# VectorE writes the low part of the next weights before the mixer's steps instead of after them

**Profiler page.** The page is one execution under the profiler, slowest core; times in us unless marked ns, Lnnn a source line. Parts: engine busy times, 40 slices in busy tenths (PEclk is TensorE's granted clock), DMA queues, the critical chain, the costliest instruction groups (busy, mean ns, idle before and its releaser), DMA issues.

```text
span 2985.6 us, 46708 instructions
## 1 busy us (share of the span) xinstructions
PE 2811.6 (94%) x18508; PEld 2648.6 (89%) x18508; DVE 1808.8 (61%) x2959; ACT 1426.9 (48%) x2328; POOL 515.0 (17%) x487
## 2 busy tenths in 40 slices
PE   8999898998887999999999999999988799999898
PEld 6999798987677998999999999988876799889898
DVE  3544578766586553465446656887665765536665
ACT  4433355565344563454335445646642465534443
POOL 1000242222023320020002001622110332101000
PEclk9999899998997999999999999999988799999899
DMA  4333243443531343233334553344343234333454
GB/s 168 122 127 120 93 138 117 152 148 103 164 107 59 119 148 127 93 127 128 127 121 149 184 177 131 130 138 146 133 146 94 78 107 142 135 102 127 143 184 161
DMA packets 107705, 389.32 MB, mean 130 GB/s; under 512 B 19776, under 2 KB 42176, under 8 KB 76768
## 3 DMA queue, kind: packets, MB, share of 16 engines
q1 hardware_dynamic: 106448, 383.65, 37.9%
q10 hardware_dynamic: 1040, 2.69, 0.2%
HBM read 376.10 MB, written 10.19 MB: 129 GB/s over the span
## 4 chain that ended last, share of the span: by engine, by line
PE 78%; DVE 12%; ACT 4%; issue 3%; POOL 2%; DMA 2%; SPq 0%; DVEq 0%; POOLq 0%; ACTq 0%
PE ps L1694 23%; PE ps L1695 21%; PE ps L1696 21%; DVE wr L309 2%; POOL proj_a L1231 2%; PE ps L904 1%; PE ps L1041 1%; DVE x L444 1%; DMA free_a<-in_ic 1%; PE ps L816 1%; ACT wr L302 1%; DVE hr_a L450 1%; DVE shared L1387 1%; DVE shared L1379 1%; PE ps L1027 1%
## 5 line engine op out<-in xcount | busy, mean ns | idle before, releaser
L302 ACT ACTIVATE wr<-stage 128x1024 fp32r<-128x1024 f32 (+1 forms) x668 | 693.1, 1038 | 1260.4 <-PE ps L1696 1230.5
L309 DVE TENSOR_TENSOR wr<-stage,wr 128x1024 fp32r<-128x1024 f32 (+1 forms) x668 | 829.1, 1241 | 160.8 <-ACT wr L302 156.2
L1694 PE MATMUL ps<-hr_a,wr 128*128 128x384 f32 x1904 | 664.4, 349 | 39.0 <-DVE hr_a L450 26.7
L1695 PE MATMUL ps<-hr_a,wr 128*128 128x384 f32 x1904 | 646.2, 339 | 0.0
L1696 PE MATMUL ps<-hr_a,wr 128*128 128x384 f32 x1904 | 645.3, 339 | 0.0
L1694 PE MATMUL ps<-hr_b,wr 128*128 128x256 f32 x1904 | 565.9, 297 | 20.5 <-DVE hr_b L450 16.0
L1695 PE MATMUL ps<-hr_b,wr 128*128 128x256 f32 x1904 | 547.9, 288 | 0.0
L1696 PE MATMUL ps<-hr_b,wr 128*128 128x256 f32 x1904 | 547.2, 287 | 0.0
L1694 PEld LDWEIGHTS ps<-hr_a,wr 128*128 128x128 f32 x1904 | 363.7, 191 | 61.1 <-DVE hr_a L450 25.5
L1694 PEld LDWEIGHTS ps<-hr_b,wr 128*128 128x128 f32 x1904 | 374.7, 197 | 37.2 <-issue 16.4
L1695 PEld LDWEIGHTS ps<-hr_b,wr 128*128 128x128 f32 x1904 | 375.5, 197 | 2.4 <-issue 1.9
(11 more groups left out here) (335 smaller groups left out, 3875.6 us busy)
## 6 DMA issues: line engine op xcount, KB each, us to landing
stage<-in_wgu SPq DMA_DIRECT2D x176, 1024.0 KB, 4.9
stage<-in_wd SPq DMA_DIRECT2D x128, 512.0 KB, 4.2
stage<-in_w_in SPq DMA_DIRECT2D x48, 1024.0 KB, 4.9
stage<-in_wd SPq DMA_DIRECT2D x64, 384.0 KB, 3.6
stage<-in_w_out SPq DMA_DIRECT2D x16, 1024.0 KB, 4.8
free_a<-in_ic SPq DMA_DIRECT2D x16, 256.0 KB, 5.8
free_b<-bias_table SPq DMA_DIRECT2D x16, 256.0 KB, 4.9
free_b<-in_kc SPq DMA_DIRECT2D x16, 256.0 KB, 4.5
```

What stands on the lines that cost most here:

```text
L302: act.activation(split_of(b, 0), raw_of(b), ACT.Copy).then_inc(w_hi, 1)
L309: dve.tensor_tensor(split_of(b, 1), raw_of(b), split_of(b, 0).bitcast(F32), ALU.subtract).then_inc(w_lo, 1)
L1694: pe.matmul(out, hi[:, k], v[:, 0, k], start=(k == 0), stop=False)
L1695: pe.matmul(out, hi[:, k], v[:, 1, k], start=False, stop=False)
```

**Starting point.**

| what | value |
|---|---|
| median of three runs | 2992.09 us |
| the profiled execution: its own time; its span | 2987.37 us; 2985.6 us |
| TensorE matmul busy | 2811.6 us (94%) |
| VectorE busy | 1808.8 us (61%) |
| ScalarE busy | 1426.9 us (48%) |
| GpSimd busy | 515.0 us (17%) |
| low part on VectorE (L309), 668 times | 829.1 us, 1241 ns each |
| high part on ScalarE (L302), 668 times | 693.1 us, 1038 ns each |
| VectorE's idle time before L309 | 160.8 us, of it 156.2 us put down to L302 |

**Task.**

```python
def half_ffn(x, norms, w_gu, w_down):
    h = rms_norm(x, norms[0])
    g, u = jnp.split(h @ w_gu, 2, axis=-1)
    return x + 0.5 * rms_norm((jax.nn.silu(g) * u) @ w_down, norms[1])

def token_mixer(h, past, w_in, w_out, ...):
    (q_a, k_a, v_a, qi, ki, wi, q_b, f_b, i_b, g_b, glu) = jnp.split(h @ w_in, SPLIT_POINTS, axis=-1)
    ...
    o_a = dsa_prompt(...)              # index scores, top-k of the keys, softmax attention (or dsa_block)
    S_new, o_b = hgrn_prompt(...)      # gated recurrence in chunks of 64 (or hgrn_chunk)
    o_c, buf_new = conformer_conv(glu, buf, conv_w, conv_b, ln_g, ln_b)
    mix = jnp.concatenate([o_a, hgrn_output(o_b, ...), o_c], axis=-1) @ w_out
    ...

def trunk_layer(x, past, ...):
    x = half_ffn(x, norm_ffn1, ffn1_w_gate_up, ffn1_w_down)
    m, st = token_mixer(rms_norm(x, norm_mix[0]), past, w_in, w_out, ...)
    x = x + rms_norm(m, norm_mix[1])
    return half_ffn(x, norm_ffn2, ffn2_w_gate_up, ffn2_w_down), st
```

**Patch.** VectorE issues the low part of block b+3 right behind the eviction of block b and ahead of the ticks beside block b. Its wait, for ScalarE's high part of b+3, moves with it. Nothing else is touched; every instruction is still issued once.

```diff
                         else:
                             dve.tensor_tensor(g.y[:, b.at], g.y[:, b.at], src, ALU.add).then_inc(evac, 1)
+                        split_lo(dve, b.b + 3)
                         for part, tick in ticks_beside(b):
                             part.dve(dve, tick)
-                        split_lo(dve, b.b + 3)
```

**Effect.** The kernel now needs 2.3% more time.

The changed kernel takes 3061.95 us (median of four runs, 3060.44 to 3068.65) against 2995.4 us for the kernel before, run beside it: 1.0231 times as long, 95% interval 1.0211 to 1.0251, or about 67 us more. The profiled execution is the slowest of the four, 3068.65 us, and that of the kernel before, 2987.37 us, was faster than each of its timed runs, so differences between the two profiles add up to 81 us and not to 67.

The account below looks back on a forecast made before the run. The prediction took TensorE, busy for 94% of the span, to bound the kernel. It summed 2992 + 28 (mixer-step waits) - 14 (shorter waits for low part and cache tiles) = 3006 us, between 2982 and 3032.

Parts of the forecast that it names:

- a loss of 28 us at the mixer's steps: TensorE's waits for mixer steps grow: 22 us at recurrence levels, some 6 us at norm and attention steps.
- a gain of 14 us: TensorE's 8.6 us wait for the low part goes; cache-tile transfers start about 1 us earlier in six places.
- The mechanism: In a recurrence level VectorE has two low parts, not one, and waits for the first one's high part: about 1.6 us more.
- the term for the levels: Recurrence levels: about 1.6 us more each, seven such places a layer over both groups, 14 in all, so 22 us.
- the level that the forecast was read from: TensorE's products start after a 2.70 us gap, just as VectorE ends its last step; claimed about 1.6 us more.
- such slack: Most levels have slack for one more low part and earlier stage-tile release removes most waits: about 2970 us; faster, 0.23.
- priced at 6 us together with attention: Norm and attention steps that TensorE also waits for: some 6 us more.

**Why the prediction had the right direction and the wrong size.**

The forecast was 3006 us, slower by 14: a loss of 28 us at the mixer's steps less a gain of 14 us. The kernel became 67 us slower.

**The mechanism was the one forecast.** VectorE works through its steps in order. With the low part moved ahead, a recurrence level's last step on VectorE has two low parts ahead of it and not one, and first waits for ScalarE's high part; TensorE waits for that step before the next level's products. With the changed order at the recurrence levels alone, the kernel took 3034.22 us against 2994.74, 1.35% more: 40 of the 67 us. That is the main cause. In the traces of the kernel before and of the changed kernel, TensorE's waits beside the levels grew by 35 us. The early wait and the moved work share in it alike: beside group A's levels TensorE waited 9.7 us longer in a kernel with the wait alone, 10.2 us longer with the work alone, and 20.6 us longer with both.

**The step that failed: the term for the levels, 14 places at 1.6 us, 22 us. It counted only places where TensorE already waited and put the other levels at nothing.** With the change at the levels alone the term measured 40 us. TensorE had waited at 14 places beside the levels, as many as the forecast counted, and its waits there grew from 30.0 to 47.3 us: 17.3 us more, 1.2 us a place, so this part came out below the term. In the level that the forecast was read from, the wait grew from 2.70 to 3.41 us, by 0.71 and not by 1.6 us: the low part came in front with 1.23 us and a wait of 0.33, much as forecast, but a step that had taken 1.38 us beside a GpSimd instruction took 0.55 us at its new time. What the term lacked are 11 other places where TensorE had not waited; these made it wait 17.6 us. In one of them VectorE's chain from eviction to last step grew from 5.37 to 7.87 us, while TensorE is ready after 5.75 us: 0.38 us of slack turned into a wait of 2.25 us. The forecast named such slack only as what would make the change a gain, and did not hold it against the moved work.

**A second term was left out: TensorE's clock.** A level's 24 products took 1.61 us in a stretch granted the full 2.4 GHz and 2.94 us in one level of a stretch with a mean granted clock of 0.89. Between the two profiled executions the time granted at 1.2 GHz rose from 241.7 to 313.4 us, and the busy time of the same 18508 matmuls by 27.2 us, a third of their difference. The Trainium skill, "TensorE: Matmul & The Clock Gate", section "HAM oscillation — how this bites in real kernels", describes a loop whose waits for DMA make TensorE's next work start at half clock, and prices it at half of the throttled time. By that price the added 71.7 us would cost an estimated 36 us; the 27.2 us measured as busy time are under it and of its size. The two executions are extremes of their kernels, though: by the median granted clock of their runs (0.958 in thirteen before, 0.952 in four after) the time at 1.2 GHz rose by an estimated 43 us, which at 27.2 us for 71.7 makes an estimated 16 of the 67 us, a quarter. Which wait lowers the clock is not shown: the products behind one wait of 2.25 us ran at full clock.

**The norm preparations were priced at 6 us together with attention; they cost 16 us.** With the changed order only there, the kernel took 1.0052 times as long. The forecast gave these steps a price without working it out. What came about is a ring: ScalarE's next high part stands behind its own preparation steps, these wait for VectorE's steps, and those now stand behind a low part that waits for ScalarE's high part. A turn takes 4.27 us beside blocks that take TensorE 2.88 us, and TensorE then waited 10.5 us in one place for ScalarE's last square.

**The gain of 14 us did not come.** TensorE's wait for the low part itself fell from 8.6 to 5.0 us and not to nothing, and its wait for cache tiles from 22.4 to 19.7 us: 6.3 us. With the changed order at all blocks that have neither a level nor a norm preparation beside them, the kernel was 0.15% slower, so that even there no gain is left. TensorE had waited for the low part at 6 places only, since it is written three blocks ahead.

**What stays open.** The three parts (levels 1.35%, preparations 0.52%, the rest 0.15%) add up to 2.0% of the 2.3%; the remainder was not taken apart. Writing one slice ahead and the others behind the steps took 1.0154 times as long, but the split low part took VectorE 940 us in all and not 829, so the total tells nothing certain of the wait's share.

**What to carry to other kernels.**

In an engine's program order, put first what another engine waits for next, and last what has blocks of slack; work that is needed three blocks later may well come last. Before moving an operation forward, add its wait to its own time, hold the sum against the slack of every step that it passes, also of those for which nobody waits yet, and look for a ring in which the engine that it waits for stands in turn behind those steps. Where TensorE is the bound, price a new wait with the clock too: here a quarter to a third of the added time was TensorE's own work running slower.

**What the runs showed of the hardware.**

The price of GpSimd's company moved from one VectorE instruction to the next. In the recurrence level that begins at 522.09 us before and at 533.02 us after the change, the low part took 1.72 us before and 1.23 us after, and the level's first step took 0.55 and then 1.38 us; each time the long one began while GpSimd was adding two tiles, before

```profile
523.74 1.02 POOL L1231 TENSOR_TENSOR proj_a<-proj_a,shared 128x384 f32<-128x384 f32 x1 [4.38 <-ACT shared L1170]
```

and after:

```profile
534.66 1.55 POOL L1231 TENSOR_TENSOR proj_a<-proj_a,shared 128x384 f32<-128x384 f32 x1 [6.95 <-ACT shared L1170]
```

The Trainium skill, "SBUF — State Buffer", section "Who interferes with whom", says that a VectorE instruction with two inputs in SBUF contends with GpSimd's reads there and that one waits for the other; the traces agree, with about 0.5 to 0.8 us a meeting in this level.
